# Moving the slot rows of one token tile from VectorE to GpSimd at the end of a mixer and expert step

## The diff under test

For tile 2 the four steps `gy0 * gate0`, `+ x1`, `gy1 * gate1`, `+ x1` are put on GpSimd, as two products in place in `gy` and two sums into `x1`. VectorE did the same with two fused instructions, `combine(2)`. GpSimd starts them when the slots of tile 2 have landed. VectorE does the final product of tile 1 first, then waits for GpSimd's signal, then adds the last pass's rows to tile 2.

```diff
+        pool_sum = sem("pool_sum")
...
             scatter_at(idx[:, 1, PAIRS - 2:PAIRS - 1])
+            for s in range(2):
+                g.wait_ge(back_in[2][s], 16)
+                own.then(g.tensor_scalar(gy[:, s, 2, :], gy[:, s, 2, :], gate[:, s, POS[2]:POS[2] + 1], None, ALU.mult))
+                own.then(g.tensor_tensor(x1[:, 2, :], gy[:, s, 2, :], x1[:, 2, :], ALU.add))
+            g.sem_inc(pool_sum, 1)
...
             slot(1, 0, x1[:, 0, :]).then_inc(added[0], 1)
             add_last(1, 2)
             final(0, x1[:, 0, :])
-            combine(2)
+            final(1, x1[:, 1, :])
+            d.wait_ge(pool_sum, 1)
             add_last(2, 3)
-            final(1, x1[:, 1, :])
             final(2, x1[:, 2, :])
```

## The program it belongs to

```python
SEQ, D_MODEL, N_EXPERTS, D_EXPERT = 512, 1024, 32, 256   # 512 prompt tokens + 32 sample tokens, float32

def rms_norm(x, g):
    y = x * rsqrt(mean(x * x, axis=-1) + 1e-6)
    return y * g

def hier_moe(x, ...):                       # gates: two nonzero weights per token
    h = silu(einsum('td,edf->tef', x, w_gate)) * einsum('td,edf->tef', x, w_up)
    h = h * gates[..., None]
    return einsum('tef,efd->td', h, w_down)

yp, ys = mixer_sublayer(...)                # prompt rows, sample rows
yp = yp + hier_moe(rms_norm(yp, norm2), ...)
ys = ys + hier_moe(rms_norm(ys, norm2), ...)
yp, ys = rms_norm(yp, norm_f), rms_norm(ys, norm_f)
```

## The kernel as it stood

| what | us |
|---|---|
| median of three runs | 623.35 |
| the profiled execution's own time | 622.29 |
| its span | 620.5 |
| TensorE busy in the span | 591.4 (95%) |
| VectorE busy | 321.1 (52%) |
| ScalarE busy | 232.6 (37%) |
| GpSimd busy | 53.0 (9%) |

### Profiler output for the unedited kernel

How to read it: one execution, slowest core, us unless ns; L and a number is a source line. 1 busy time by engine, 2 the same in 40 slices (tenths; PEclk the granted TensorE clock), 3 DMA queues, 4 the chain that set the end, 5 groups by cost and what they waited for, 6 DMA issues and landing times.

```text
span 620.5 us, 8828 instructions
## 1 busy us (share of the span) xinstructions
PE 591.4 (95%) x2860; PEld 352.3 (57%) x2860; DVE 321.1 (52%) x702; ACT 232.6 (37%) x413; POOL 53.0 (9%) x126
## 2 busy tenths in 40 slices
PE   7999999999999999999999989999999988988895
PEld 4876796777768677777566743433333333333331
DVE  4649787767767676776665876112111212211137
ACT  6451417375574747547364331111211121111124
POOL 1200001000000000000000012212121211121000
PEclk9999999999999999999999999999999999999999
DMA  8332319922222322221499879999999999999995
GB/s 318 128 135 88 118 34 359 387 77 76 74 69 101 109 68 76 76 84 52 178 343 419 306 274 376 412 419 419 417 420 419 423 418 421 420 417 422 413 386 211
DMA packets 34842, 160.78 MB, mean 259 GB/s; under 512 B 6528, under 2 KB 6912, under 8 KB 23040
## 3 DMA queue, kind: packets, MB, share of 16 engines
q1 hardware_dynamic: 29200, 149.66, 61.5%
q0 software_dynamic: 5472, 10.63, 4.6%
q10 hardware_dynamic: 144, 0.15, 0.1%
HBM read 155.01 MB, written 14.17 MB: 273 GB/s over the span
## 4 chain that ended last, share of the span: by engine, by line
PE 68%; SPq 11%; DMA 9%; DVE 6%; ACT 3%; issue 2%; DVEq 0%; ACTq 0%; POOLq 0%
PE ps L1617 14%; PE ps L1619 13%; PE ps L1618 13%; SPq L564 10%; PE ps L2026 10%; PE ps L2056 5%; DMA wslot<-in_wmoe 5%; PE ps L1758 2%; PE ps L1793 2%; DMA raw<-in_wmix 2%; DVE x L1570 1%; DMA ytok<-yo,idx 1%; PE ps L1740 1%; DMA gy<-ytok 1%; PE ps L1784 1%
## 5 line engine op out<-in xcount | busy, mean ns | idle before, releaser
L2026 PE MATMUL ps<-wslot,xgT 128*64 128x512 f32 x512 | 118.0, 594 | 7.8 <-DMA wslot<-in_wmoe 7.3
L1617 PE MATMUL ps<-xh,wh 128*128 128x512 f32 x256 | 102.5, 400 | 0.0
L1619 PE MATMUL ps<-xl,wh 128*128 128x512 f32 x256 | 99.9, 390 | 0.0
L1618 PE MATMUL ps<-xh,wl 128*128 128x512 f32 x256 | 99.9, 390 | 0.0
L757 ACT ACTIVATE wh<-raw 128x1024 fp32r<-128x1024 f32 x48 | 50.7, 1058 | 119.0 <-PE ps L1619 100.6
L2026 PEld LDWEIGHTS ps<-wslot,xgT 128*64 128x64 f32 x512 | 38.7, 137 | 82.0 <-issue 81.3
L1010 DVE TENSOR_TENSOR wl<-raw,wh 128x1024 fp32r<-128x1024 f32 x48 | 58.6, 1222 | 23.1 <-ACT wh L757 21.8
L2056 PE MATMUL ps<-wslot,hT 128*64 128x512 f32 x264 | 62.3, 598 | 4.2 <-ACT hT L968 2.2
L1523 DVE SCALAR_TENSOR_TENSOR hm<-ps,rt,hs 128x128 f32<-128x128 f32 x24 | 7.3, 345 | 112.9 <-ACT hs L965 112.9
L1617 PEld LDWEIGHTS ps<-xh,wh 128*128 128x128 f32 x256 | 48.1, 188 | 16.1 <-issue 6.7
L1619 PEld LDWEIGHTS ps<-xl,wh 128*128 128x128 f32 x256 | 48.1, 188 | 10.6
(11 more groups left out here) (356 smaller groups left out, 832.1 us busy)
## 6 DMA issues: line engine op xcount, KB each, us to landing
wslot<-in_wmoe SPq DMA_DIRECT2D x91, 1024.0 KB, 19.9
raw<-in_wmix SPq DMA_DIRECT2D x56, 512.0 KB, 4.0
wslot<-in_wmoe SPq DMA_DIRECT2D x8, 512.0 KB, 23.9
gy<-ytok SPq DMA_DIRECT2D x8, 512.0 KB, 10.3
xt<-in_x SPq DMA_DIRECT2D x4, 512.0 KB, 7.8
x<-in_x SPq DMA_DIRECT2D x4, 512.0 KB, 4.5
xnd<-x SPq DMA_DIRECT2D x4, 512.0 KB, 9.5
wslot<-in_wmoe SPq DMA_DIRECT2D x8, 256.0 KB, 4.8
```

The costliest lines, as they stand in the source:

```text
L1617: pe.matmul(out, sh, mh_, start=start, stop=False)
L1618: pe.matmul(out, sl, mh_, start=False, stop=False)
L1619: return pe.matmul(out, sh, ml_, start=False, stop=stop)
L2026: l = pe.matmul(ps[CAP * s:CAP * s + CAP, 2, :], xgT[:, c, CAP * s:CAP * s + CAP], first_at[s * 4 + c] if first_at and c < 4 else wslot[q] ...
```

## Timing with the edit

Change in run time: +1.1%.

| | us |
|---|---|
| before, median of 6 runs on the chip of this comparison | 622.66 (622.01 to 623.87) |
| changed, median of 6 runs | 629.86 (627.46 to 631.52) |
| ratio, 95% interval | 1.0108 (1.0083 to 1.0133) |
| span of the profiled execution, changed | 628.6 |

The change makes the kernel slower: the medians lie 7.2 us apart, and the ratio puts the loss at 1.1%. When the changed kernel was run again on another chip, it took 628.74 us against 623.33 us, 5.4 us more, a ratio of 1.0089 (1.0068 to 1.0110).

What follows compares the result with a forecast made beforehand. The VectorE-ScalarE chain in the tail sets the end, with tile 2's last add waiting for GpSimd until 613.1 us, 2.1 us later than now: 623.35 + 2.1 = 625.5 us, range 623.8 to 628.5 us.

Steps and rivals of the forecast that it cites:

- The path: In the last 15 us, the end moves with GpSimd's finish if later than 611.01 us; 7.0 us follow the add's start.
- The sum: Tile 2's landing plus four GpSimd passes: GpSimd done at 613.1 us, 2.1 us later than now.
- GpSimd's start: GpSimd starts when tile 2's slots land, estimated near 605 and 606 us, with reads of 10.3 us in the median.
- The pace of GpSimd: Four whole passes over 128x1024 on GpSimd: 9.1 us at 2.28 us each, 7.1 us with both products at 1.28 us.
- The products: GpSimd's two products for tile 2: 2.28 us each by width, or 1.28 us each at VectorE's pace.
- The sums: GpSimd's two sums for tile 2: 2.28 us each, scaled by width from 1139 ns for 128x512.
- The meeting with VectorE: Some stalls between VectorE and GpSimd, reading the same SBUF at once, can come on top; no row prices them.
- The rival that interference alone is the loss: Rival stated before a follow-up run: GpSimd's work beside VectorE slows VectorE through shared SBUF, 626 us or more; no chance given.
- The rival that the new order on VectorE is the loss: Rival stated before a follow-up run: VectorE's new order alone costs the time, near 629.9 us; no chance given.
- The prediction's case for a time that is not slower: All four passes at 1.28 us, GpSimd done about 610.2 us, time 622.5 us; chance faster 0.04, within 0.2% 0.18.

## Afterwards

### Why the prediction was right in direction and too small

**The main cause.** VectorE waits for four serial passes over 128x1024 on GpSimd, which it did itself before in two fused instructions of 2.60 us together. The changed kernel's GpSimd is busy with them from 607.35 to 619.05 us, 11.70 us: 2.85 + 3.40 + 2.84 + 2.34 us and 0.27 us between them. VectorE idles 7.65 us for its signal, and the last add of tile 2, that of the last pass's rows, starts 17.65 us after the first slot's landing in place of 11.16 us. That is 6.49 us later, where the medians differ by 7.2 us (622.66 to 629.86 us) and by 5.4 us on a second chip. With one slot of the two given back to VectorE the kernel took 625.06 us, against 623.52 us before on that chip: 1.5 us above before, so most of the loss went with half of GpSimd's work.

**The path: right.** The prediction said that the end moves microsecond for microsecond with the time at which GpSimd is done, and that 7.0 us pass between the start of the last add of tile 2 and the end of the last final product. They pass: 619.13 to 626.13 us. It also said that the final product of tile 1 fits in front of the wait; it does, and VectorE then has nothing to do.

**The sum.** Counted from the first landing, the prediction had the last add at 13.25 us (5.15 us to GpSimd's start and 8.1 us of passes). It came at 17.65 us, 4.40 us later: 3.6 us of that are the passes, 0.7 us GpSimd's start and 0.1 us the hand-over to VectorE.

**GpSimd's start: right within a microsecond.** Tile 2's first slot was estimated to land near 605 us, 5.15 us after the first landing. GpSimd started 5.87 us after it, and 5.43 us in a second trace of the changed kernel. In the first trace the read of that slot is 10.99 us of the chain of waits, where the prediction took the median of 10.3 us.

**The pace of GpSimd: this step failed.** The prediction gave the four passes 8.1 us, between 7.1 and 9.1 us; they took 11.70 us. Of the 3.6 us that are missing, the products are 2.1 us, the sums 1.2 us (1.0 us of it from both engines working in SBUF at once) and the gaps between the passes, which the prediction left out, 0.3 us:
- The products. The forecast had 1.28 us (VectorE's pace) to 2.28 us, twice the 1139 ns of GpSimd's one wide instruction of 128x512. They took 2.85 and 2.84 us, against 1.78 us each in the middle that was taken. The product of one tensor is slower on GpSimd than the two-input sum (2.34 us), where the forecast let it be the faster of the two. The instruction of 128x512 was another operation, and scaling it by width gave no bound. In "GPSIMD Engine Reference", section "Engine selection", the Trainium skill calls one-input work on GpSimd roughly line-rate; the trace disagrees, since this product takes 2.84 us against 1.28 us for VectorE's fused product and sum of the same size.
- The sums. 2.28 us each was forecast as the slow case, and 2.34 us is what a free one takes. The same page, in "Instruction dispatch", gives a floor of about 2.5 cycles an element for two inputs; that is an estimate of 2.1 us for 1024 at its 1.2 GHz, and the trace lies 10% above.
- The meeting with VectorE, in which both engines read SBUF, the on-chip memory, at once. The prediction named it, said that no row prices it, and gave it no term of its own in the sum. The final product of tile 1 had started at 610.20 us when GpSimd's sum started at 610.28 us; the sum took 3.40 us. With that VectorE product moved behind the wait, the same sum took 2.43 us. In the other trace of the changed kernel the sum started first: the VectorE product grew from 1.28 to 3.17 us and GpSimd's next product from 2.84 to 3.69 us. By "SBUF — State Buffer", section "SBUF: two separate sides", the Trainium skill says that a VectorE instruction with two SBUF inputs and a GpSimd instruction that reads SBUF share a port pair, and that whichever starts first holds it for the whole instruction. The order of starts decides who waits in these traces too. But a VectorE product with two SBUF inputs that started at 608.80 us, 1.45 us into GpSimd's product, took its plain 1.28 us, so the hold did not last the whole instruction as the profile draws it.

**The rival that interference alone is the loss: real, but not this kernel's cause.** With VectorE keeping its own sum and GpSimd doing the same four passes on unused buffers with nobody waiting, the kernel took 627.48 us, 3.96 us above before: VectorE's sum of tile 2 grew from 2.60 to 5.42 us and its final product of tile 1 from 1.28 to 2.81 us, both on the path to the end. In the changed kernel only VectorE's final product of tile 1 meets a GpSimd sum. Moving it behind the wait left the median as it was (628.77 against 628.74 us, side by side); the traces show 0.84 us less to the last add, too little for these runs to confirm. The 10.75 us that the four passes take when none is lengthened are enough: the last add then starts 5.10 us later than before, and that kernel is 4.5 us slower than before on one chip and 5.4 us on another.

**The rival that the new order on VectorE is the loss: out.** With the final product of tile 1 ahead of VectorE's own sum of tile 2, and no work on GpSimd, the kernel took 624.69 us against 623.52 us before, 1.2 us more.

**The prediction's case for a time that is not slower** needed all four passes on GpSimd at VectorE's 1.28 us. None ran below 2.34 us.

### What to carry to other kernels

Before work goes to GpSimd to relieve VectorE, look at who waits for the result, and compare the whole serial chain on GpSimd with what it replaces: four passes of 2.3 to 2.9 us stood here against two fused ones of 1.3 us, in a tail in which VectorE's work sets the end. GpSimd's small share of busy time before the change, 9% of the span, gives no hint of it. Take the price of a pass from the same operation, not from another one scaled by width. And work on GpSimd is not free even where nobody waits for it, if VectorE reads two SBUF tensors at the same time on the path to the end: here that cost 3.96 us.

### What the runs showed of the hardware that I had not expected

- GpSimd's product of a 128x1024 float32 tensor with a scalar for each partition (2.84 us) is slower than its sum of two such tensors (2.34 us).
- A GpSimd sum holds a VectorE instruction with two SBUF inputs nearly to its own end: one that started at 610.08 us, 0.15 us behind a sum of 2.43 us, took 3.37 us for 1.28 us of work. Beside GpSimd's product it depends on where the VectorE instruction starts: one that started 1.45 us into it took its plain 1.28 us. One that started 1.02 us into a product that was itself lengthened, to 3.69 us, took 2.03 us.
- Part of the difference between single executions comes from a stretch that the change doesn't touch. In some executions TensorE's granted clock fell from 2.4 to 1.2 GHz for about 7 us ahead of the first experts' products; in the changed kernel's first trace, read in windows of 1 us, it is 0.50 of full speed from 365 to 371 us. These are the lines of the busy times by window (window, its length, PE, PEld, VectorE, ScalarE, GpSimd busy, granted clock, DMA share, GB/s), first of the changed kernel's first trace, then of its second:

```profile
365.00:370.00 5.00, 5.00 (x40) 2.52 (x39) 2.35 (x14) 0.94 (x2) 2.20 (x2) 0.50 0.40 135
```

```profile
365.00:370.00 5.00, 4.28 (x44) 2.04 (x43) 2.98 (x17) 1.52 (x3) 2.14 (x2) 1.00 0.33 116
```

The first experts' gated product then starts at 380.23 us in the first and at 379.10 us in the second (379.00 us before the change). That is 1.1 us of the 1.9 us between the two spans, 628.6 and 626.7 us, and 1.2 us of the 1.63 us by which the changed kernel's first trace reaches the tail later than the kernel before. From 362 to 364 us, before it fell, TensorE was busy for 1.67 us; in the second trace, where it did not fall, for 1.76 us. What made the clock fall in one execution and not in another was not tried. The kernel with GpSimd's work on unused buffers had it too, and the one with the product of tile 1 behind the wait had it in one of its two traces.
